# Expert weights in items of half the model width, and the upward product in two passes over the sub-blocks

## The chip, the cores and the metric

The kernel runs on one core of one Trainium2 chip. The metric is the device time of one execution in microseconds. An execution of the kernel before took 1574.47 us at the median of three runs (1566.2 to 1575.83).

## The reference

Two layers over 256 tokens of width 1024, batch 1, all in float32. Layer 0 is a mixer (spatial gating and a bidirectional state-space scan) and a dense SwiGLU. Layer 1 is latent attention and then the part that the change touches: a SwiGLU with 8 experts, of which each token takes its best two.

```
y_e(x) = (silu(x @ w1[e]) * (x @ w3[e])) @ w2[e]      # w1, w3: 1024 x 3584, w2: 3584 x 1024
y(x)   = gate_1 * y_e1(x) + gate_2 * y_e2(x)          # e1, e2: the two largest router logits
```

So there are 512 pairs of token and expert. Which expert gets how many is known only when the router has run. All 8 experts' weights, 352 MB, have to be read once.

## The kernel before, in words

**Sub-blocks.** The tokens of an expert are gathered into sub-blocks (subs) of 64 (`SUB`). An expert has 1 to 4 of them (`SUBS`), 15 at most in all (`UNITS`); the gathered, transposed activations of all subs lie in `hg`. With these inputs there are 11.

**The loop.** The inner width 3584 is cut into 7 chunks of 512 (`F_CHUNKS`). One pass of the expert loop is a pair: one chunk of two experts, A (side 0) and B (side 1). There are 4 pairs per chunk and 28 passes (`PAIRS`). The loop is a real one on every engine (`eng.Fori`); each engine reads from a plan how many subs A and B have (`n_a`, `n_b`, in `pair_of`, L341) and from where the counts of the semaphores go on (`base_a`, `base_b`). The work of subs 1 to 3 stands inside branches: `all_subs(eng, n, body)` writes `body(0)`, then `if n > 1: body(1); if n > 2: body(2); ...`, nested (`later_subs`, L355).

**Items.** A pair's weights come in six items of 2 MB (128 x 4096 floats), one per slot of the ring: slot 0 is A's w1, 1 A's w3, 2 B's w1, 3 B's w3, 4 A's w2, 5 B's w2. Each of the upward items holds all 1024 rows of 512 columns of one matrix. SyncE issues them in this order, 0 to 5, pair after pair (L418). Before each it waits until TensorE has freed that slot (`slot_used[m]`). It waits in order: nothing behind a waiting item is issued. TensorE waits for the landing at the first use of each item (`landed(m)`, L1710).

**TensorE's order in one pair.** `up_a(s)` for every sub of A: 16 matmul calls with w1 into the left half of a PSUM bank (`half(0, s, 0)`), then 16 with w3 into the right half. `up_b` does the same for B; after the first half of B's first sub it turns (transposes) the activations of all subs of A (`turn`, L1751), which ScalarE and VectorE have made meanwhile: SiLU of the left half (L771), times the right half (L1214). Then `down_a(s)`, 8 calls with A's w2 each (L1758), with the turns of B's first two subs in the middle of its first, then B's other turns, and `down_b(s)`. ScalarE copies each turned tile (L775). VectorE adds each downward result to `ye` (L1220). GpSimd copies the activations of the coming subs into `hg_now` (L474), side B once the previous pair's upward work is done and side A once this pair's A is.

**When slots come free.** The first matmul of a stage that follows the last use of an item signals it. Slots 0 and 1: the first matmuls of `up_b`. Slots 2 and 3: the first matmuls of `down_a`. Slot 4: the first of `down_b`. Slot 5: the first of the next pair's `up_a`.

**PSUM.** The eight banks are assigned by three tables. The upward results alternate between banks 0 and 1 for A and 2 and 0 for B, so that from the third sub on a sub waits for the product of an earlier one.

Of the kernel before, what the change touches and what calls it, by code (L numbers as in the profile page):

```python
# [15 lines left out]
ACT = mybir.ActivationFunctionType  # L16
AX = mybir.AxisListType

P = 128
D, T = 1024, 256  # L20
KD, TT = D // P, T // P
# [14 lines left out]
SUBS = T // SUB  # L36
# [51 lines left out]
def trunk(nc, x_in, keep_in, a_in, c_in, d_in, pre_in, moe_in, out, upto=4):  # L88
    ctx = ExitStack()
    with ctx:  # L90
# [269 lines left out]
        def all_subs(eng, n, body):  # L360
            body(0)
            later_subs(eng, n, body)

        UP_BANK = ((0, 1, 0, 1), (2, 0, 2, 0))
        TURN_BANK = (3, 4, 3, 4)
        DOWN_BANK = ((5, 6, 5, 6), (7, 5, 7, 5))

        def y_tile(m):  # L370
            return bank[m][:, 0:T]
# [134 lines left out]
        def _(eng):  # L506
# [239 lines left out]
            if upto == 4:  # L746

                for i in range(4):
                    eng.wait_ge(tok_mm, i + 1)
                    cut = slice((i % 2) * 512, (i % 2) * 512 + 512)  # L750
                    eng.activation(tok_hi[:, i // 2, cut], bank[i][:, :], ACT.Copy)
                    eng.activation(h_tok[:, i // 2, cut], bank[i][:, :], ACT.Copy).then_inc(tok_act, 1)
                eng.wait_ge(gdiff_ready, 1)
                eng.activation(gates[:, 1, :], gates[:, 0, :], ACT.Exp).then_inc(gexp_ready, 1)

                for a, b in HALVES:
                    for k in range(KD):
                        eng.wait_ge(hg_mm, KD * (a > 0) + k + 1)
                        eng.activation(hg[:, a:b, k, :], bank[k][:, 0:(b - a) * SUB].rearrange("p (a b) -> p a b", a=b - a), ACT.Copy)\
                            .then_inc(hg_act, 1)  # L760
                eng.wait_ge(rows_mm, 1)
                for i in range(2):
                    eng.activation(rows[:, 2 * i:2 * i + 2, :], bank[i].rearrange("p (a b) -> p a b", a=2), ACT.Copy)\
                        .then_inc(rows_act, 1)
                eng.wait_ge(plan_ready, 1)
                with eng.Fori(0, PAIRS) as b:
                    n_a, n_b, base_a, base_b = pair_of(eng, b)

                    def silu(side, base, s):
                        eng.wait_ge(e_up, base + (s + 2))  # L770
                        eng.activation(act_e[:, s, :], bank[UP_BANK[side][s]][:, 0:256], ACT.Silu).then_inc(e_silu, 1)  # L771

                    def turned(side, base, s):
                        eng.wait_ge(e_turned, base + (s + 1))
                        eng.activation(act_t[side][s], bank[TURN_BANK[s]][:, 0:256], ACT.Copy).then_inc(e_copied, 1)  # L775

                    all_subs(eng, n_a, lambda s: silu(0, base_a, s))
                    all_subs(eng, n_a, lambda s: turned(0, base_a, s))
                    all_subs(eng, n_b, lambda s: silu(1, base_b, s))
                    all_subs(eng, n_b, lambda s: turned(1, base_b, s))  # L780
                norm(4, True)
# [476 lines left out]
        def _(eng):  # L1258
# [403 lines left out]
            if upto == 4:  # L1662
# [44 lines left out]
                with eng.Fori(0, PAIRS) as b:  # L1707
                    n_a, n_b, base_a, base_b = pair_of(eng, b)
                    def landed(m):
                        eng.wait_ge(item_in[m], b * 16 + 16 * (USES[m] + 1))  # L1710

                    def piece(m, k):
                        return ring[:, m, :].rearrange("p (k n) -> p k n", k=k)

                    def half(side, s, which, freed=()):
                        w = piece(2 * side + which, KD)
                        if s == 0:
                            landed(2 * side + which)
                        for k in range(KD):
                            for j in range(2):  # L1720
                                ins = eng.matmul(bank[UP_BANK[side][s]][64 * j:64 * j + 64, 256 * which:256 * which + 256],  # L1721
                                                 hg_now[:, side, s, k, :], w[:, k, 256 * j:256 * j + 256],
                                                 start=k == 0, stop=k == KD - 1, tile_position=(0, 64 * j))
                                if k == 0 and j < len(freed):
                                    ins.then_inc(slot_used[freed[j]], 1)
                        return ins

                    def up_a(s):
                        eng.wait_ge(hg_ready, base_a + (s + 1))
                        if s == 0:  # L1730
                            eng.wait_ge(e_act, base_a + 1)
                        elif s >= 2:
                            eng.wait_ge(e_act, base_a + s)
                        half(0, s, 0, () if s else (5,))
                        half(0, s, 1).then_inc(e_up, 1)

                    def up_b(s):
                        eng.wait_ge(hg_ready, base_b + (s + 1))
                        if s:
                            eng.wait_ge(e_act, base_b + max(s, 1))  # L1740
                        half(1, s, 0, () if s else (0, 1))
                        if s == 0:
                            all_subs(eng, n_a, lambda r: turn(base_a, r))
                        half(1, s, 1).then_inc(e_up, 1)

                    def turn(base, s):
                        eng.wait_ge(e_act, base + (s + 2))
                        if s >= 2:
                            eng.wait_ge(e_copied, base + (s - 1))
                        for q in range(2):  # L1750
                            ins = eng.transpose(bank[TURN_BANK[s]][:, q * P:(q + 1) * P], act_e[:, s, q * P:(q + 1) * P], ident)  # L1751
                        ins.then_inc(e_turned, 1)

                    def down_half(side, s, ts, freed=()):
                        w = piece(4 + side, 4)
                        for t in ts:
                            for j in range(2):
                                ins = eng.matmul(bank[DOWN_BANK[side][s]][64 * j:64 * j + 64, :],  # L1758
                                                 act_t[side][s][:, (t % 2) * P + (t // 2) * 64:(t % 2) * P + (t // 2) * 64 + 64],
                                                 w[:, t, 512 * j:512 * j + 512], start=t == 0, stop=t == 3,  # L1760
                                                 tile_position=(0, 64 * j))
                                if t == 0 and j < len(freed):
                                    ins.then_inc(slot_used[freed[j]], 1)
                        return ins

                    def down_a(s):
                        eng.wait_ge(e_copied, base_a + (s + 1))
                        if s == 0:
                            eng.wait_ge(e_added, base_a + 1)
                            landed(4)  # L1770
                        elif s >= 2:
                            eng.wait_ge(e_added, base_a + s)
                        down_half(0, s, (0, 1), () if s else (2, 3))
                        if s == 0:
                            turn(base_b, 0)
                            later_subs(eng, n_b, lambda r: turn(base_b, r), 1, 2)
                        down_half(0, s, (2, 3)).then_inc(e_down, 1)

                    def down_b(s):
                        eng.wait_ge(e_copied, base_b + (s + 1))  # L1780
                        if s == 0:
                            landed(5)
                        else:
                            eng.wait_ge(e_added, base_b + s)
                        down_half(1, s, (0, 1, 2, 3), () if s else (4,)).then_inc(e_down, 1)

                    all_subs(eng, n_a, up_a)
                    all_subs(eng, n_b, up_b)
                    all_subs(eng, n_a, down_a)
                    later_subs(eng, n_b, lambda s: turn(base_b, s), 2)  # L1790
                    all_subs(eng, n_b, down_b)
                all_units = eng.value_load(total_int[0:1, 0:1], min_val=E_N * F_CHUNKS, max_val=UNITS * F_CHUNKS)
                eng.wait_ge(spread_ready, UNITS)
# [26 lines left out]
def layout(inp):  # L1820
# [115 lines left out]
    by_tile = a["moe_w2"][0].reshape(E_N, -1, 4, 2, P).transpose(0, 1, 3, 2, 4).reshape(E_N, -1, D)  # L1936
    for c in range(F_CHUNKS):
        for e in range(E_N):
            for n, which in enumerate(("w1", "w3")):
                moe[c, e // 2, 2 * (e % 2) + n] = tiles(a["moe_" + which][0][e][:, c * 512:(c + 1) * 512], 512)  # L1940
            moe[c, e // 2, 4 + e % 2] = tiles(by_tile[e, c * 512:(c + 1) * 512], D)
    moe = moe.reshape(PAIRS, MOE_SLOTS, P, ITEM)
    out["moe"] = moe
# [20 lines left out]
```

## Time and profile before

| | |
|---|---|
| median of the runs | 1574.47 us |
| the profiled execution | 1573.14 us |
| its span, first to last instruction | 1571.4 us |
| granted TensorE clock, mean | 0.964 |
| TensorE busy | 1412.2 us, 90% |
| VectorE, ScalarE, GpSimd busy | 26%, 20%, 5% |
| bytes moved by DMA | 466.40 MB, mean 297 GB/s |
| expert loop, first to last matmul | 645.6 to 1535.4 us |

A row of the profile's page names the line of the kernel, the engine, the operation and the tiles it writes and reads, then how often it ran, how long it was busy in all and on the average, and how long its engine stood idle just before it and what ended that. TensorE is told in two: PE the matmuls, PEld the loading of weights, which overlaps them; the instructions of its sequencer (branches, waits, register work) are told under PEldq. In float32 each matmul call of the kernel gives two matmuls and two weight loads. L1721 is the upward product, L1758 the downward one.

The loop is the larger part of the span. Ahead of it, up to 645 us, lie layer 0, the attention and the routing, which the change does not touch.

### The profile page before, as it was taken

The numbers are of one execution on the slowest core, as the hardware profiler recorded it, in microseconds if no ns is written. First come the engines' busy times: TensorE is split into PE (matmuls) and PEld (weight loads), VectorE is DVE, ScalarE is ACT, GpSimd is POOL, SyncE is SP. The second block draws the span as 40 slices with busy tenths as digits, with TensorE's granted clock in tenths as the row PEclk, the third lists the DMA queues.
The fourth block names the chain that finished last, engine by engine and source line by source line (L and its number), as shares of the span: only waits on it lengthen the run. The fifth ranks groups of instructions, "written<-read, shape, count | busy, mean of one in ns | idle before, by whom it ended". The sixth has DMA issues, their size and how long they took to land.

```text
span 1571.4 us, 29071 instructions
## 1 busy us (share of the span) xinstructions
PE 1412.2 (90%) x11756; PEld 945.5 (60%) x11757; DVE 413.5 (26%) x779; ACT 309.3 (20%) x541; POOL 82.9 (5%) x109
## 2 busy tenths in 40 slices
PE   4788768999988997998998999899899899899996
PEld 3675657999987576644554454555455455455455
DVE  5884125555422325033101010010011011010102
ACT  5732124333321223210011101011011101001101
POOL 0140000000000001200000000000000000000000
PEclk9999889999999897999999999999999999999998
DMA  9345665444375206499889989989989999998940
GB/s 373 130 168 209 248 262 215 161 161 166 151 305 226 96 0 270 161 372 428 375 354 429 406 354 429 407 354 431 427 360 403 430 384 377 427 408 355 428 205 28
DMA packets 33118, 466.40 MB, mean 297 GB/s; under 512 B 3680, under 2 KB 3808, under 8 KB 4256
## 3 DMA queue, kind: packets, MB, share of 16 engines
q1 hardware_dynamic: 32832, 464.56, 71.7%
q8 instruction: 49, 0.80, 0.2%
q0 software_dynamic: 224, 0.93, 0.2%
q14 instruction: 13, 0.11, 0.0%
HBM read 464.42 MB, written 1.05 MB: 296 GB/s over the span
## 4 chain that ended last, share of the span: by engine, by line
PE 72%; DMA 17%; DVE 6%; issue 2%; ACT 2%; DVEq 0%; SPq 0%; POOLq 0%; POOL 0%; PEldq 0%; ACTq 0%
PE psum L1721 24%; DMA ring<-in_moe 15%; PE psum L1758 14%; PE psum L1507 8%; PE psum L1524 4%; PE psum L1473 4%; PE psum L1390 2%; DMA ring<-in_pre 2%; PE psum L1278 2%; PE psum L1581 1%; PE psum L1548 1%; PE psum L1751 1%; PE psum L1799 1%; PE psum L1352 1%; PE psum L1694 1%
## 5 line engine op out<-in xcount | busy, mean ns | idle before, releaser
L1721 PE MATMUL psum<-ring 128*64 128x256 f32 x4928 | 549.9, 382 | 30.4 <-DMA ring<-in_moe 27.2
L1721 PEld LDWEIGHTS psum<-ring 128*64 128x64 f32 x4928 | 352.2, 138 | 229.1 <-DMA ring<-in_moe 39.4
L1214 DVE TENSOR_TENSOR arena<-arena,psum 128x256 f32<-128x256 f32 x77 | 32.4, 421 | 552.6 <-ACT arena L771 550.0
L771 ACT ACTIVATE arena<-psum 128x256 f32<-128x256 f32 x77 | 29.5, 383 | 583.8 <-PE psum L1721 583.8
L1220 DVE TENSOR_TENSOR arena<-arena,psum 128x512 f32 x77 | 53.0, 688 | 244.6 <-PE psum L1758 244.6
L1758 PE MATMUL psum<-ring,arena 128*64 128x512 f32 x448 | 107.4, 599 | 5.8 <-DMA ring<-in_moe 5.8
L1758 PE MATMUL psum<-ring,spread 128*64 128x512 f32 x448 | 101.5, 595 | 3.8 <-DMA ring<-in_moe 3.8
L1507 PE MATMUL psum<-sq_r,arena_r 128*128 128x256 f32 x352 | 99.2, 282 | 1.5 <-PE psum L1524 1.5
L1507 PE MATMUL psum<-h_r,arena_r 128*128 128x256 f32 x352 | 98.8, 281 | 0.0
L1507 PE MATMUL psum<-sq_r,ring_r 128*128 128x256 f32 x352 | 98.6, 280 | 0.0
L1036 DVE TENSOR_TENSOR ring_r<-ring,arena_r 128x1024 fp32r<-128x1024 f32 x66 | 77.0, 1221 | 64.8 <-ACT arena_r L678 64.6
L474 POOL COPY ring<-arena 128x512 f32 x77 | 46.0, 613 | 808.5 <-PE psum L1721 783.2
L678 ACT ACTIVATE arena_r<-ring 128x1024 fp32r<-128x1024 f32 x66 | 65.1, 1050 | 81.6 <-PE psum L1524 47.1
L1758 PEld LDWEIGHTS psum<-ring,spread 128*64 128x64 f32 x448 | 31.0, 137 | 66.8 <-issue 57.7
L1278 PE MATMUL psum<-ring,cs_rows 128*32 128x128 f32 x1536 | 52.3, 297 | 20.4 <-DVE mod L833 10.6
L1507 PEld LDWEIGHTS psum<-sq_r,arena_r 128*128 128x128 f32 x352 | 66.1, 188 | 2.5 <-issue 2.4
L1524 PE MATMUL psum<-arena_r 128*128 128x256 f32 x352 | 63.8, 282 | 2.9 <-PE psum L1507 2.9
L1507 PEld LDWEIGHTS psum<-sq_r,ring_r 128*128 128x128 f32 x352 | 66.3, 188 | 0.0
L1507 PEld LDWEIGHTS psum<-h_r,arena_r 128*128 128x128 f32 x352 | 66.1, 188 | 0.0
L1278 PEld LDWEIGHTS psum<-ring,cs_rows 128*32 128x32 f32 x1536 | 46.6, 120 | 26.0 <-issue 21.0
L1758 PEld LDWEIGHTS psum<-ring,arena 128*64 128x64 f32 x448 | 29.6, 136 | 47.8 <-issue 44.6
L1473 PE MATMUL psum<-h,ring 128*128 128x256 f32 x256 | 56.5, 381 | 0.7 <-DVE h L1120 0.5
(296 smaller groups left out, 1346.6 us busy)
## 6 DMA issues: line engine op xcount, KB each, us to landing
ring<-in_moe SPq DMA_DIRECT2D x168, 2048.0 KB, 13.5
ring<-in_pre SPq DMA_DIRECT2D x48, 2048.0 KB, 10.6
ring<-in_pre SPq DMA_DIRECT2D x5, 1024.0 KB, 5.0
ring<-in_pre SPq DMA_DIRECT2D x1, 1536.0 KB, 12.0
arena<-in_pa SPq DMA_DIRECT2D x1, 1154.0 KB, 5.6
x<-in_x SPq DMA_DIRECT2D x1, 1024.0 KB, 7.6
out<-h SPq DMA_DIRECT2D x1, 1024.0 KB, 3.9
ring<-in_pre SPq DMA_DIRECT2D x1, 768.0 KB, 8.5
```

The lines of the kernel that those rows point to most:

```text
L474: eng.tensor_copy(hg_now[:, side, s], hg[:, bass.ds(unit_at(start, s), 1)].rearrange("p a b c -> p (a b) c"))\
L678: eng.activation(hi_piece(f, n), w, ACT.Copy).then_inc(whi_ready, 1)
L1036: eng.tensor_tensor(ffn_piece(f, n, ring_r)[1], w, hi_piece(f, n).bitcast(F32), ALU.subtract).then_inc(wlo_ready, 1)
L1214: eng.tensor_tensor(act_e[:, s, :], act_e[:, s, :], bank[UP_BANK[side][s]][:, 256:512], ALU.mult)\
L1220: eng.tensor_tensor(own_y, own_y, bank[DOWN_BANK[side][s]], ALU.add).then_inc(e_added, 1)
L1278: ins = eng.matmul(ada_bank(a)[32 * j:32 * j + 32, 0:P], cs_rows[:, k, :], w[:, k, j * P:(j + 1) * P], start=k == 0, stop=k == KD - 1, til ...
L1390: ins = eng.matmul(bank[6 + m // 2][:, (m % 2) * T:(m % 2) * T + T], w[:, k, m * P:(m + 1) * P], h[:, k, :], start=k == 0, stop=k == KD - 1)
L1473: ins = eng.matmul(bank[base + t // 2][:, (t % 2) * T:(t % 2) * T + T], w[:, k, m * P:(m + 1) * P], src[:, k, :], start=k == 0, stop=k == ...
L1507: ins = eng.matmul(bank[f % 4][:, o:o + T], w[:, k, :], v[:, k, :], start=k == 0 and j == 0, stop=k == KD - 1 and j == 2)
L1524: ins = eng.matmul(bank[4 + m // 2][:, (m % 2) * T:(m % 2) * T + T], w[:, m * P:(m + 1) * P], v[:, f % 4, :], start=f == 0 and m % 2 == 0 ...
L1721: ins = eng.matmul(bank[UP_BANK[side][s]][64 * j:64 * j + 64, 256 * which:256 * which + 256], hg_now[:, side, s, k, :], w[:, k, 256 * j:25 ...
L1758: ins = eng.matmul(bank[DOWN_BANK[side][s]][64 * j:64 * j + 64, :], act_t[side][s][:, (t % 2) * P + (t // 2) * 64:(t % 2) * P + (t // 2) * ...
```

## The change

The four upward items of a pair are cut otherwise. In place of w1 and w3, each with all 1024 rows, an item now holds half of the rows (512) of both w1 and w3. Item 0 is the first half of A's rows, item 1 the second, items 2 and 3 the same for B. Bytes, slots, the order of issue and the downward items stay.

TensorE now makes a first pass over all subs of an expert with the first item (both w1 and w3, 32 calls' half), leaving each sub's sum open in a bank of its own, and then a second pass over all subs with the second item. So four banks are held for four subs, and the bank tables and the waits on `e_act`, `e_copied` and `e_added` change with that. Slot 0 is signalled by the first matmul of A's second pass, slot 1 by that of B's first, slot 2 by that of B's second, slot 3 by that of `down_a`; slots 4 and 5 as before.

How many subs are in the second pass depends on the count. It is written by `both_halves` inside the chain of branches of the first pass: after the first halves of sub s, either there is a further sub (go one deeper), or the second halves of subs 0 to s follow right there. The text holds the second half once for one sub, twice for two, three times for three and four times for four.

```diff
-        UP_BANK = ((0, 1, 0, 1), (2, 0, 2, 0))
-        TURN_BANK = (3, 4, 3, 4)
-        DOWN_BANK = ((5, 6, 5, 6), (7, 5, 7, 5))
+        UP_BANK = ((0, 1, 2, 3), (3, 2, 1, 0))
+        TURN_BANK = ((4, 5, 6, 7), (3, 2, 1, 0))
+        DOWN_BANK = ((4, 5, 4, 5), (6, 7, 6, 7))
...
-                    def half(side, s, which, freed=()):
-                        w = piece(2 * side + which, KD)
+                    def up(side, s, h, freed):
+
+                        m = 2 * side + h
                         if s == 0:
-                            landed(2 * side + which)
-                        for k in range(KD):
-                            for j in range(2):
...
+                            landed(m)
+                        w = ring[:, m, :].rearrange("p (k c n) -> p k c n", k=4, c=2)
+                        out = bank[UP_BANK[side][s]]
+                        for k in range(4):
+                            for which in range(2):
+                                for j in range(2):
+                                    ins = eng.matmul(out[64 * j:64 * j + 64, 256 * which:256 * which + 256],
+                                                     hg_now[:, side, s, 4 * h + k, :], w[:, k, which, 256 * j:256 * j + 256],
+                                                     start=h == 0 and k == 0 and which == 0, stop=h == 1 and k == 3,
+                                                     tile_position=(0, 64 * j), skip_group_check=True)
+                                    if s == 0 and k == 0 and which == 0 and j == 0:
+                                        ins.then_inc(slot_used[freed], 1)
+                        if h == 1:
+                            ins.then_inc(e_up, 1)
...
+                    def up_a(s, h):
+                        if h == 0:
+                            eng.wait_ge(hg_ready, base_a + (s + 1))
+                            if s == 0:
+                                eng.wait_ge(e_act, base_a + 1)
+                        up(0, s, h, 0 if h else 5)
+
+                    def up_b(s, h):
+                        if h == 0:
+                            eng.wait_ge(hg_ready, base_b + (s + 1))
+                            if s == 0:
+                                eng.wait_ge(e_act, base_a + ((n_a & 4) + 1))
+                            else:
+                                eng.wait_ge(e_act, base_b + 1)
+                        up(1, s, h, 2 if h else 1)
+                        if s == 0 and h == 0:
+                            eng.wait_ge(e_added, base_a + 1)
+                            all_subs(eng, n_a, lambda r: turn(0, base_a, r))
...
-                        down_half(0, s, (0, 1), () if s else (2, 3))
+                        down_half(0, s, (0, 1), () if s else (3,))
...
-                    all_subs(eng, n_a, up_a)
-                    all_subs(eng, n_b, up_b)
+                    def both_halves(n, body, s=0):
+
+                        body(s, 0)
+                        if s + 1 == SUBS:
+                            for r in range(SUBS):
+                                body(r, 1)
+                        else:
+                            with eng.If(n > s + 1):
+                                both_halves(n, body, s + 1)
+                            with eng.Else():
+                                for r in range(s + 1):
+                                    body(r, 1)
+
+                    both_halves(n_a, up_a)
+                    both_halves(n_b, up_b)
```

## Rows read from the trace of the kernel before

**Rows 1.** The page: span, engines, queue, chain, groups (busy us, mean ns, idle us before).

```profile
span 1571.4 us, 29071 instructions
...
PE 1412.2 (90%) x11756; PEld 945.5 (60%) x11757; DVE 413.5 (26%) x779; ACT 309.3 (20%) x541; POOL 82.9 (5%) x109
...
q8 instruction: 49, 0.80, 0.2%
...
PE psum L1721 24%; DMA ring<-in_moe 15%; PE psum L1758 14%; PE psum L1507 8%; PE psum L1524 4%; PE psum L1473 4%; PE psum L1390 2%; DMA ring<-in_pre 2%; PE psum L1278 2%; PE psum L1581 1%; PE psum L1548 1%; PE psum L1751 1%; PE psum L1799 1%; PE psum L1352 1%; PE psum L1694 1%
...
L1721 PE MATMUL psum<-ring 128*64 128x256 f32 x4928 | 549.9, 382 | 30.4 <-DMA ring<-in_moe 27.2
...
L1214 DVE TENSOR_TENSOR arena<-arena,psum 128x256 f32<-128x256 f32 x77 | 32.4, 421 | 552.6 <-ACT arena L771 550.0
L771 ACT ACTIVATE arena<-psum 128x256 f32<-128x256 f32 x77 | 29.5, 383 | 583.8 <-PE psum L1721 583.8
L1220 DVE TENSOR_TENSOR arena<-arena,psum 128x512 f32 x77 | 53.0, 688 | 244.6 <-PE psum L1758 244.6
```

**Rows 2.** One chunk: us, busy of PE, PEld, DVE, ACT, POOL; PEclk, DMA share, GB/s.

```profile
1209.86:1335.90 126.04, 119.79 (x904) 64.20 (x902) 12.19 (x22) 13.34 (x26) 6.57 (x11) 1.00 0.95 399
```

**Rows 3.** Timeline of TensorE, pairs of one chunk: start, us, instructions [idle before].

```profile
1189.14 10.53 PE L1721 MATMUL psum<-ring 128*64 128x256 f32 x96
...
1210.85 10.53 PE L1721 MATMUL psum<-ring 128*64 128x256 f32 x96
1221.31 0.44 PE L1751 MATMUL psum<-keep,arena 128*128 128x128 f32 x2
...
1236.14 3.67 PE L1721 MATMUL psum<-ring 128*64 128x256 f32 x32 [1.25 <-DMA ring<-in_moe]
1241.03 3.67 PE L1721 MATMUL psum<-ring 128*64 128x256 f32 x32 [1.22 <-DMA ring<-in_moe]
...
1283.13 10.53 PE L1721 MATMUL psum<-ring 128*64 128x256 f32 x96
1293.59 0.44 PE L1751 MATMUL psum<-keep,arena 128*128 128x128 f32 x2
...
1315.41 4.92 PE L1721 MATMUL psum<-ring 128*64 128x256 f32 x44
```

**Rows 4.** TensorE's waits for items, 1210 to 1336 us: us in total, times, longest.

```profile
PE psum L1721 <- DMA ring<-in_moe: 4.5, 4, 1.2
...
PE psum L1758 <- DMA ring<-in_moe: 1.7, 2, 1.1
```

**Rows 5.** SyncE: its waits for L1758 (whole span), its issues in the pair at 1283.13.

```profile
SPq L418 <- PE psum L1758: 424.4, 54, 21.4
...
L418 SPq DMA_DIRECT2D ring<-in_moe x2: 332/332/333, 1290.8 to 1291.4; - x2
...
DMA to landing us min/median/max: 7.6/9.7/11.8
...
L418 SPq DMA_DIRECT2D ring<-in_moe x2: 332/332/333, 1305.6 to 1306.2; - x2
```

**Rows 6.** DMA view by queue, first of 640 to 700 us, then of 700 to 1510 us.

```profile
q8 instruction: 6, 0.10, 0.7%
...
q1 hardware_dynamic: 22138, 322.38, 95.2%
```

**Rows 7.** Branches of the sub-block chains; TensorE's first pass; loop branch and plan load.

```profile
L355 PEldq COMPARE_BRANCH  x245: 65/208/1857, 650.5 to 1531.0; - x123
...
654.25 2.81 PE L1721 MATMUL psum<-ring 128*64 128x256 f32 x23 [0.48 <-issue]
...
L355 PEldq COMPARE_BRANCH  x1: 208/208/208, 1219.2 to 1219.2; - x1
...
L1707 PEldq COMPARE_BRANCH  x1: 209/209/209, 1279.2 to 1279.2; - x1
...
L1710 PEldq FUSED_REGOPS  x1: 37/37/37, 1280.5 to 1280.5; - x1
```

More of the change, by code:

```diff
@@ L774, in turned @@
                         eng.wait_ge(e_turned, base + (s + 1))
-                        eng.activation(act_t[side][s], bank[TURN_BANK[s]][:, 0:256], ACT.Copy).then_inc(e_copied, 1)
+                        eng.activation(act_t[side][s], bank[TURN_BANK[side][s]][:, 0:256], ACT.Copy).then_inc(e_copied, 1)
                     all_subs(eng, n_a, lambda s: silu(0, base_a, s))
@@ L1710, in landed @@
                         eng.wait_ge(item_in[m], b * 16 + 16 * (USES[m] + 1))
-                    def piece(m, k):
-                        return ring[:, m, :].rearrange("p (k n) -> p k n", k=k)
-                    def half(side, s, which, freed=()):
-                        w = piece(2 * side + which, KD)
+                    def up(side, s, h, freed):
+                        m = 2 * side + h
                         if s == 0:
-                            landed(2 * side + which)
-                        for k in range(KD):
-                            for j in range(2):
[L1721 to L1744, printed above, removed]
@@ L1746, in turn @@
-                    def turn(base, s):
+                            landed(m)
[10 more added lines that the diff above has]
+                                        ins.then_inc(slot_used[freed], 1)
@@ L1747, in turn @@
+                    def turn(side, base, s):
                         eng.wait_ge(e_act, base + (s + 2))
-                        if s >= 2:
-                            eng.wait_ge(e_copied, base + (s - 1))
                         for q in range(2):
-                            ins = eng.transpose(bank[TURN_BANK[s]][:, q * P:(q + 1) * P], act_e[:, s, q * P:(q + 1) * P], ident)
+                            ins = eng.transpose(bank[TURN_BANK[side][s]][:, q * P:(q + 1) * P], act_e[:, s, q * P:(q + 1) * P], ident)
@@ L1752, in turn @@
                         ins.then_inc(e_turned, 1)
                     def down_half(side, s, ts, freed=()):
-                        w = piece(4 + side, 4)
+                        w = ring[:, 4 + side, :].rearrange("p (k n) -> p k n", k=4)
                         for t in ts:
@@ L1772, in down_a @@
                             eng.wait_ge(e_added, base_a + s)
-                        down_half(0, s, (0, 1), () if s else (2, 3))
+                        down_half(0, s, (0, 1), () if s else (3,))
                         if s == 0:
-                            turn(base_b, 0)
-                            later_subs(eng, n_b, lambda r: turn(base_b, r), 1, 2)
+                            turn(1, base_b, 0)
+                            later_subs(eng, n_b, lambda r: turn(1, base_b, r), 1, 2)
                         down_half(0, s, (2, 3)).then_inc(e_down, 1)
@@ L1785, in down_b @@
                         down_half(1, s, (0, 1, 2, 3), () if s else (4,)).then_inc(e_down, 1)
-                    all_subs(eng, n_a, up_a)
-                    all_subs(eng, n_b, up_b)
+                    def both_halves(n, body, s=0):
[11 more added lines that the diff above has]
+                    both_halves(n_b, up_b)
                     all_subs(eng, n_a, down_a)
-                    later_subs(eng, n_b, lambda s: turn(base_b, s), 2)
+                    later_subs(eng, n_b, lambda s: turn(1, base_b, s), 2)
                     all_subs(eng, n_b, down_b)
@@ L1938, in layout @@
         for e in range(E_N):
-            for n, which in enumerate(("w1", "w3")):
-                moe[c, e // 2, 2 * (e % 2) + n] = tiles(a["moe_" + which][0][e][:, c * 512:(c + 1) * 512], 512)
+            both = np.stack([a["moe_" + n][0][e][:, c * 512:(c + 1) * 512].reshape(KD, P, 512) for n in ("w1", "w3")], axis=1)
+            for hf in range(2):
+                moe[c, e // 2, 2 * (e % 2) + hf] = both[4 * hf:4 * hf + 4].transpose(2, 0, 1, 3).reshape(P, -1)
             moe[c, e // 2, 4 + e % 2] = tiles(by_tile[e, c * 512:(c + 1) * 512], D)
```

## The prediction

> **What bounds it now.** I read the profile from the outside in. The page [rows 1] gives the span and says that TensorE is busy 90% of it; the chain of waits puts 24% on the upward matmuls (L1721), 14% on the downward ones (L1758) and 15% on the landing of expert items. Nearly all of those landings lie in the expert loop, some 890 us of the span. There TensorE and the weight stream are nearly level: one chunk of four pairs takes 126.0 us with a DMA share of 0.95 [rows 2].
>
> The timeline of TensorE shows one chunk instruction by instruction [rows 3]. In every pair, expert A has one sub-block (96 matmuls, 64 of A and 32 of B, then two transposes) and B has 2, 1, 1 or 3. An unstalled pair (1,2) takes 1315.41 - 1283.13 = 32.28 us. A pair (1,1) takes 21.7 us (1210.85 - 1189.14). The pair (1,3) would take 21.7 + 2 x 10.6, about 43 us. Four pairs are thus 118.8 us of TensorE work. The rest, 7.3 us, is six waits for items, 4.5 + 1.7 = 6.2 us [rows 4], and some 0.17 at each for the modelled end of the matmul before it. Inside this starved run starts are 4.89 us apart (1236.14, 1241.03, both behind a wait): the pace at which items land. 24 items at 4.88 are 117.1 us, so the stream stands idle for 9 us of each chunk and TensorE starves later for lack of them.
>
> Where does it idle? SyncE's waits in the loop [rows 5] are all for slots that TensorE frees. In the pair (1,2) that starts at 1283.13, the next pair's items 0 and 1 are issued at 1290.8 and items 2 and 3 only at 1305.6, when down_a has started. A fresh transfer needs 7.6 us: items land at 1298.4 and 1303.3, and the next at 1313.2. That one gap is 5.0 us of idle stream.
>
> **The change, step by step.**
>
> (1) Earlier release. Each half-sub is 32 matmuls, 3.49 us [rows 3]. Slot 0 is now freed after the first halves of A (3.5 us earlier), slot 1 at the start of B (unchanged), slot 2 at the start of B's second halves (in the pair (1,2) at 1283.13 + 6.98 + 0.37 + 2 x 3.49 = 1297.5 instead of 1305.6), slot 3 still at down_a. So in place of items 2, 3, 4 and 5, items 3, 4 and 5 wait behind down_a: item 2 lands right behind item 1, item 3 takes the place that item 2 had (1313.2 for 1318.1). The stream gains one item, 4.9 us per chunk, and TensorE's starved stretch shrinks by that: 7.3 to 2.4 us. Over 7 chunks: **-34 us**. All of it is the ceiling of this step's mechanism; the ceiling of any release order is 7 x 7.3 = 51 us.
>
> (2) Later need. B's w-items are needed one h0 pass apart (3.5 us times n_b instead of 3.5): only the pair (1,3) gains, inside the 7.3 already counted. 0.
>
> (3) The matmuls. Same count and shape, order changed between w1 and w3 columns. The mean stays 382 ns [rows 1]. 0; no row excludes a few us either way.
>
> (4) New waits. The turn of A waits for the last add of the previous pair, which ends about 0.7 us after its matmuls (688 ns [rows 1]), ten us before the turn. up_b(1) waits for A's products (0.38 + 0.42 us [rows 1]), which 3.49 + 0.37 us of matmuls cover. The products of B come 3.5 us apart instead of 7.0, the last at the same moment. If such a cover were gone, each would cost about 1 us a pair. 0.
>
> (5) The code. Each matmul call in this kernel gives two matmuls and two weight loads (4928 = 77 subs x 64, for 32 calls). A sub is 164 instructions: 77 x 164 = 12,628 of the 23,513 that the page counts on TensorE [rows 1]. The rest, 10,885, and the loop's own text, 8 subs x 164 = 1,312 and some 95 waits and branches, were brought in 49 instruction packets of 16 KB: about 250 instructions a packet. So the loop's text is 5.6 packets. The DMA view shows 6 of them in the first pass and a bit, and none in the 810 us after that [rows 6]: today's loop stays in TensorE's instruction memory. The change writes A's and B's second halves out 1 + 2 + 3 + 4 times each, 10 instead of 4, 12 more halves of 64 instructions: 2,175 instructions, 8.6 packets, lying across 9 or 10. The trace of before does not show whether that many stay. If they don't, some come anew in each of 28 passes.
>
> The Trainium skill has a rule for that: its page "Runtime: NRT & Kernel Launch", section "Instruction fetch mechanics", gives TensorE 128 KiB, 2048 instructions, in 16 KiB blocks, and says that a taken branch to a target outside what is loaded waits for a DMA. By it today's loop fits, the trace agrees (16 KB packets, none in the steady loop), and the new one does not. No run here shows the limit itself.
>
> What is a missing block worth? Branches of the loop take 208 ns at the median, and one took **1857 ns**, in the first pass [rows 7]: the lower price. The upper one: TensorE stood at 654.25 with nothing to wait for, 3.8 us after the branch at 650.5, the earliest in that row [rows 7]. Take the middle, 2.8 us. The sequencer has cover: it takes the loop's branch at 1279.2 [rows 7], 3.9 us ahead of the first matmul of the next pair at 1283.13 [rows 3], and loading the plan and the first waits keep it up to 1280.5, 1.3 us. At the least two blocks come anew (those that first and last blocks push out), one after the other at the loop's head: 2 x 1.86 + 1.3 - 3.9 = 1.1 us per pair; with 2.8 each **3.0 us**; with 3.8 each 5.0. If the two forward jumps miss as well (over A's block of 768 instructions and over B's, where the sequencer is 2.1 us ahead: branch 1219.2, transposes 1221.31), another 1.7 each: 8.4. Below: nothing, if all stays loaded. I take 3.0, since two blocks are the fewest by which such a loop can miss and 2.8 lies between the only two rows.
>
> Any such stall comes on top of TensorE's own 118.8, and eats the waits for items first: a chunk is 118.8 + 4 x 3.0 = 130.8 against 126.1. **Sum:** 7 x 4.7 = +33 us on the profiled execution's own 1573.1 us, which stands 1.3 below the median shown: 1606 us. The point from which the code decides is 1.8 us per pair (7.3 / 4).
>
> **Rivals.**
> (F) The forecast, instruction blocks refetched at more than 2.4 us a pair: 1606, from 1590 to 1662 (5.0 us a pair), with every jump missing 1573 + 7 x (33.6 - 7.3) = 1757. For it: the size of the text, the 1857 ns. Against: that branch ran while blocks were first loaded. Chance 0.46.
> (G) The other side: the blocks stay, or are hidden by the 3.9 us of lead. Then step (1) alone counts: 1573 - 34 = 1539, up to 1552 with 0.5 us a pair. It decides below about 1 us a pair. For it: 27 passes without one packet, and a first pass that took 6 packets with only about 1 us of TensorE's time lost. Chance 0.32.
> (H) Refetched but half hidden, 1 to 2.4 us: 1552 to 1590, about 1573. Chance 0.17.
> (I) The stream gains nothing: SyncE takes slots in order, and items 3 to 5 still wait behind down_a, down_b and the next pair's up_a. Then the lead of item 2 is lost again at item 3 and only slot 0's 3.5 us in some chunks remain, with the code for free: 1565. Against it: items 3 to 5 follow at the 4.9 us pace of [rows 3]. Chance 0.05.
>
> A measurement of this kernel can tell about 1% from no change: 1558.7 to 1590.2. Faster: G with a share of H, 0.34. Same: 0.19. Slower: 0.47. The range reaches from G (1539, less 3 for the clock of the first chunk) to F's upper price for two blocks: 1536 to 1665; left out are every jump missing, about 1 in 10, and a better release than counted. F's own range is 1590 to 1665.
>
> **What would show it.** Instruction packets of TensorE's queue: 52 or 53 in all (G), or 2 to 9 more for each pass, 100 to 300 (F, H). TensorE's idle time released by "issue" ahead of L1721 at pair starts. Branches over 1 us in numbers, those of L1707 above all. Chunk period: 121 (G), about 131 (F). Waits of L1721 and L1758 for items should fall from 6.2 us per chunk to 2.4 or less in both. SyncE's wait for L1758's slots should shrink to that of items 3 to 5. I am wrong if the packets stay near 52, if they come but their branches stay under 2 us, or if a chunk still waits over 5 us for items.

## The result, and the profile after

The changed kernel takes **1841.92 us** (median of 4 runs, 1840.35 to 1844.45), against 1572.99 us of the kernel before (4 runs). The ratio is 1.172, with a 95% interval of 1.168 to 1.176: it is slower by 269 us. The forecast was slower by 33 us (1606 us), with a range up to 1665 us.

The page of the changed kernel, lines that answer to [rows 1] (busy us, mean ns, idle us before and what ended it):

```profile
span 1840.7 us, 29162 instructions
...
PE 1496.3 (81%) x11756; PEld 985.0 (54%) x11757; DVE 412.7 (22%) x779; ACT 309.5 (17%) x541; POOL 83.1 (5%) x109
...
q8 instruction: 219, 3.59, 0.9%
...
PE 78%; issue 14%; DVE 4%; DMA 2%; ACT 1%; POOLq 0%; SPq 0%; POOL 0%; DVEq 0%; PEldq 0%; ACTq 0%
...
L1722 PE MATMUL psum<-ring 128*64 128x256 f32 x4928 | 639.5, 423 | 233.2 <-issue 233.1
```

Four things are to be seen. TensorE's instruction queue moved 219 packets instead of 49. "issue", time in which an engine waits for nothing that the profile shows, has 14% of the chain. The upward matmuls, as many as before, stand idle for 233.2 us, all but 0.1 us of it behind "issue"; before it was 30.4 us, nearly all behind items. And they are busy for 639.5 us instead of 549.9, 423 ns each instead of 382.

Where it happens is plain in TensorE's timeline of one pair (1,1) (start, us, instructions, idle time before), its branches in the whole run, and the granted clock around two of its gaps (us, busy time of PE, PEld, DVE, ACT, POOL, clock, DMA share, GB/s):

```profile
1038.32 3.62 PE L1722 MATMUL psum<-ring 128*64 128x256 f32 x32
1045.79 8.81 PE L1722 MATMUL psum<-ring 128*64 128x256 f32 x64 [3.85 <-issue]
1054.53 0.44 PE L1753 MATMUL psum<-keep,arena 128*128 128x128 f32 x2
1059.25 5.36 PE L1722 MATMUL psum<-ring 128*64 128x256 f32 x32 [4.28 <-issue]
1064.43 1.89 PE L1760 MATMUL psum<-ring,arena 128*64 128x512 f32 x8
```

```profile
L1796 PEldq COMPARE_BRANCH  x77: 68/1410/6731, 643.2 to 1777.1; - x77
...
L1707 PEldq COMPARE_BRANCH  x28: 67/5800/8794, 679.5 to 1800.8; - x28
```

```profile
1038.32:1041.94 3.62, 3.62 (x34) 2.15 (x30) 0.69 (x1) 0.00 (x0) 0.00 (x0) 1.00 1.01 425
1041.94:1045.79 3.85, 0.00 (x2) 0.01 (x1) 0.00 (x0) 0.00 (x0) 0.00 (x0) 1.00 1.02 430
...
1045.79:1049.80 4.01, 4.01 (x22) 2.48 (x24) 0.00 (x0) 0.00 (x0) 0.00 (x0) 0.57 1.03 433
```

The two gaps stand exactly where the alternative parts are jumped to: after A's first halves (32 matmuls), and after B's first halves and the turns. Both jumps are the branches of L1796. The third place is the loop's own branch, L1707. 55 branches of the run last over 4 us, where those of before take 208 ns at the median [rows 7]: 34 of L1796, 17 of L1707 and 4 of L355. After such a gap TensorE runs on a lower granted clock: at 0.57 of full speed on the average of the 4 us that follow 3.85 us without a matmul, close to the lower of its two levels (1.2 of 2.4 GHz). Behind the second gap 32 matmuls take 5.36 us; ahead of the first they took 3.62.

So the loss adds up from four terms: 233.2 - 30.4 = +202.8 us of idle time before the upward matmuls, 639.5 - 549.9 = +89.6 us at the lower clock, -9.6 us of waits for items before the downward ones, and -8.6 us that the turns of before waited for VectorE's products in the first chunk. The sum is +274, and the spans differ by 269.3. Of the 5 us left, 3.9 lie ahead of the loop, which starts at 641.7 us instead of 645.6.

### The profile page after: what moved, and what is told of

The parts are those of the page before. It is cut to its first block, busy times and chain, and to the rows that moved or that the text cites. A ratio compares the mean times of both kernels' runs of the same rounds, so it can differ in the third digit from the quotient of the medians.

```text
span 1840.7 us, 29162 instructions
## 1 busy us (share of the span) xinstructions
PE 1496.3 (81%) x11756; PEld 985.0 (54%) x11757; DVE 412.7 (22%) x779; ACT 309.5 (17%) x541; POOL 83.1 (5%) x109
## 4 chain that ended last, share of the span: by engine, by line
PE 78%; issue 14%; DVE 4%; DMA 2%; ACT 1%; POOLq 0%; SPq 0%; POOL 0%; DVEq 0%; PEldq 0%; ACTq 0%
PE psum L1722 35%; PE psum L1760 15%; PE psum L1507 7%; PE psum L1524 3%; PE psum L1473 3%; PE psum L1390 2%; PE psum L1753 1%; PE psum L1581 1%; PE psum L1278 1%; DMA ring<-in_pre 1%; PE psum L1548 1%; PE psum L1814 1%; PE psum L1694 1%; PE psum L1352 1%; PE psum L1268 1%
## 5 line engine op out<-in xcount | busy, mean ns | idle before, releaser
L1722 PE MATMUL psum<-ring 128*64 128x256 f32 x4928 | 639.5, 423 | 233.2 <-issue 233.1
L1722 PEld LDWEIGHTS psum<-ring 128*64 128x64 f32 x4928 | 393.6, 153 | 481.7 <-issue 345.8
L1524 PEld LDWEIGHTS psum<-arena_r 128*128 128x128 f32 x352 | 54.1, 189 | 3.8 <-issue 3.8
```

Of the source, the lines that this page charges most:

```text
L1524: ins = eng.matmul(bank[4 + m // 2][:, (m % 2) * T:(m % 2) * T + T], w[:, m * P:(m + 1) * P], v[:, f % 4, :], start=f == 0 and m % 2 == 0 ...
L1722: ins = eng.matmul(out[64 * j:64 * j + 64, 256 * which:256 * which + 256], hg_now[:, side, s, 4 * h + k, :], w[:, k, which, 256 * j:256 * ...
```

## The experiments

**The theory** after the traces: the text of the loop no longer stays in TensorE's instruction memory, and each jump to a block that is missing stops TensorE. **The rival**: the new order of the matmuls, four sums left open in PSUM, or the new waits. "Instructions" and "blocks" below are counted in the built programs; a block is one packet, 256 instructions. "Packets" are those of TensorE's instruction queue. All kernels below compute the whole.

**The same work, its text shortened.**

```diff
-                    both_halves(n_a, up_a)
-                    both_halves(n_b, up_b)
+                    all_subs(eng, n_a, lambda s: up_a(s, 0))
+                    all_subs(eng, n_a, lambda s: up_a(s, 1))
+                    all_subs(eng, n_b, lambda s: up_b(s, 0))
+                    all_subs(eng, n_b, lambda s: up_b(s, 1))
```

> The changed kernel with the second halves of both experts written once, in a branch chain of their own behind that of the first halves. Items, order of the matmuls, banks, waits and releases are those of the change; the loop's text on TensorE is 1,418 instructions instead of 2,190. Theory (instruction blocks are fetched again in each pass because the text is too long): 49 instruction packets on TensorE's queue, no branch over 2 us in the steady loop, and step (1) of the prediction shows alone: about 1540 us (1530 to 1555), TensorE waiting 2.4 us or less per chunk for items. Rival (the new order of the matmuls, the four open sums or the new waits cost the time): it stays slow, 1750 us or more.

Measured: 1551.84 us against 1571.09, ratio 0.986 (0.984 to 0.989). 49 packets, no branch of the steady loop over 0.5 us. The page's line for the upward matmuls:

```profile
L1722 PE MATMUL psum<-ring 128*64 128x256 f32 x4928 | 551.7, 383 | 24.0 <-DMA ring<-in_moe 17.1
```

383 ns each, and 6.6 us behind "issue" in the whole run, all of it before 700 us: order, banks and waits of the change cost nothing that this run shows. The rival is out, and this version beats both kernels. Its gain of 19 us is smaller than the 34 of step (1), and a chunk still waits some 2.8 us for items, where at most 2.4 were expected.

**Where that gain comes from.** The first edit frees slot 2 late again, the second slot 0:

```diff
-                        up(1, s, h, 2 if h else 1)
+                        up(1, s, h, None if h else 1)
...
-                        down_half(0, s, (0, 1), () if s else (3,))
+                        down_half(0, s, (0, 1), () if s else (2, 3))
```

> As e1_compact, but slot 2 is freed at the first matmul of down_a together with slot 3, as before the change. Theory (the 4.9 us per chunk come from item 2's earlier release): the gain of e1_compact goes, about 1570 us (1563 to 1575), 6 to 7 us of waits for items per chunk. Rival (the gain comes from slot 0's release or from the later need of the second item): it stays within 8 us of e1_compact.

```diff
-                        up(0, s, h, 0 if h else 5)
+                        up(0, s, h, () if h else (5,))
...
-                        up(1, s, h, 2 if h else 1)
+                        up(1, s, h, (2,) if h else (0, 1))
```

> e1_compact with slot 0 freed at the first matmul of B together with slot 1, as before the change, and slot 2 still early. Theory (item 2 gives the lead, item 0's 3.5 us are not on the path): within 3 us of e1_compact, 1552 us. Rival (slot 0's earlier release gives the part of the gain that e2_late2 kept, 6 us): 1558 us.

Measured: with slot 2 late 1565.14 us, ratio 0.9955 (0.9939 to 0.9972); with slot 0 late 1560.68 us, 0.9935 (0.9919 to 0.9952). So slot 2 is worth 13 us of e1_compact's 19, and slot 0 some 3 to 9 us (3 and 6 against e5_pad140 and e6_pad180, which were measured together with it, 9 against e1_compact). The expectation that slot 0 was off the path was wrong. With slot 2 late the time was as expected, but a chunk waits 5.1 us for items, not 6 to 7.

TensorE's waits for items between 820 and 1460 us (us in total, times, longest), before and in e1_compact:

```profile
PE psum L1721 <- DMA ring<-in_moe: 22.7, 20, 1.2
PE psum L1758 <- DMA ring<-in_moe: 8.1, 10, 1.1
```

```profile
PE psum L1722 <- DMA ring<-in_moe: 14.7, 13, 1.2
```

Half of the starvation is gone, 30.8 to 14.7 us in some five chunks, and a chunk falls from 126.2 to 122.5 us.

**One expert's text at a time.** The same edit for A alone leaves B's alternative parts; for B alone, A's. The two texts are equally long, 1,805 and 1,804 instructions.

> The change with A's second halves in a chain of their own and only B's as alternative parts in the chain of branches: 1,805 instructions in the loop, 8 blocks of 256. Theory (what counts is whether the whole text stays loaded): if 1,805 still stay, as e1_compact, about 1540 us with 49 or 50 packets beyond nothing; if the block fetched ahead is one too many, some misses of 6 us at the loop's branch, up to 1540 + 28 x 4 = 1650 us. Rival (jumps over long untaken parts cost in themselves, loaded or not): half the loss of the change, about 1690 us.

> The mirror of e3_nest_b: A's second halves as alternative parts inside its chain of branches, B's in a chain of their own. The text is as long (1,804 instructions against 1,805) and ends in the same block. Since A has one sub in every pass, one jump passes over blocks 42 end to 44 and what is executed and fetched ahead is blocks 41, 42, 44 to 49: 8. Theory D (what counts are the blocks fetched, not the text): few or no misses, 1555 to 1580 us. Theory E (the whole text must fit): as e3_nest_b, 1713 us.

Measured: with B's parts left 1712.65 us, ratio 1.087 (1.081 to 1.094); with A's left **1552.37 us**, 0.987 (0.986 to 0.989). The packets, first of the one, then of the other:

```profile
q8 instruction: 160, 2.62, 0.6%
```

```profile
q8 instruction: 49, 0.80, 0.2%
```

So the length of the text does not decide. A has one sub in every pass of these inputs; its parts for more, 768 instructions, are jumped over each time, and with them one of the nine blocks that the loop would otherwise need drops out of what is fetched (the first block jumped over is still fetched ahead, and the jump ends within the last). B has 1, 2 or 3, and different passes need different blocks. The expectation for e3_nest_b had bounded it at 1650; it was 63 us more, nearer to the 1690 of its rival, by which a jump over a long untaken part costs in itself. That rival falls with e11_nest_a, where A's jump is as long as in the change and costs nothing once eight blocks are enough.

**Text that is never executed.**

```diff
                     all_subs(eng, n_a, up_a)
+                    with eng.If(n_a > SUBS + 1):
+                        for r in range(192):
+                            eng.matmul(bank[UP_BANK[0][0]][0:64, 0:256], hg_now[:, 0, 0, 0, :], ring[:, 0, 0:256],
+                                       start=True, stop=True, tile_position=(0, 0))
                     all_subs(eng, n_b, up_b)
```

> The kernel before, with 192 matmul calls (768 instructions) behind a branch that is never taken, between A's and B's upward work; nothing of them is executed. 2,179 instructions in the loop. Theory: the same work as before becomes slower by the fetches alone, 100 to 250 us, with 100 to 200 packets on TensorE's queue and one or two branches of 5 to 8 us in most passes. Rival (the change's own order, banks or waits cost the time): 1573 us, within 5.

Measured: 2069.17 us, ratio 1.319 (1.314 to 1.324), and 321 packets. The kernel before, with no instruction more to execute than a branch, loses nearly twice what the change lost. The mechanism is shown; its price (100 to 250 us) and the packets (100 to 200) had again been put too low.

**Where the limit lies.** The same padding in e1_compact, between A's and B's work, with 35, 45 and 65 calls, and in two of them calls ahead of the loop that shift it:

```diff
                 eng.sem_inc(e_up, 1)
+                for r in range(33):
+                    eng.matmul(bank[0][:, 0:P], ones[:, :], ident, start=True, stop=True)
```

> e1_compact with 35 matmul calls (140 instructions) behind a branch in the loop that is never taken: 1,561 instructions, from 41.84 to 47.93 in blocks of 256 counted from the start of TensorE's text less 29 (where the first passes of the traces fetch): it touches 7 blocks. Theory A (a loop stays loaded while its 7 blocks and the one fetched ahead make no more than 8): as e1_compact, 1552 us within 6, and 49 or 50 packets. Theory B (any text beyond about 1,420 instructions misses): over 1600 us.

> The same with 45 calls (180 instructions): 1,601 instructions, from 41.84 to 48.09, 8 blocks. Theory A: with 40 instructions more than e5_pad140, none of them executed, the loop's branch misses in many passes: 2 to 6 packets more per pass, 50 to 150 us more, 1600 to 1700 us. Theory C (the limit is 2,048 instructions of text, wherever it lies): as e5_pad140.

> e6_pad180 with 11 matmul calls more ahead of the loop (44 instructions, executed once, about 2 us): the same 1,601 instructions now lie from 42.01 to 48.26, 7 blocks. Theory A: the misses go again, 1554 us within 6. Theory B or one that counts instructions: as e6_pad180.

Measured: 1557.32, 1554.37 and 1555.52 us (ratios 0.9916, 0.9904 and 0.9905, each within 0.002), 49, 49 and 50 packets. The step at e6_pad180 did not come: I had the blocks' boundaries 44 to 88 instructions too early (29 instructions behind a multiple of 256, where the packets put them 73 to 117 behind), and so the loop lay in seven blocks in all three. e7_pad180_shift thereby tells nothing about the shift. The counts of packets gave the boundaries anew.

> e6_pad180 did not miss. The packets' totals (49 with 12,873 instructions of text, 50 with 12,917) put the blocks' boundaries 73 to 117 instructions later than taken there, so its loop lay in 7 blocks after all, 41 to 47. This one has 65 calls (260 instructions, never executed) in the same place: 1,681 instructions from block 41 to at least 48.05, 8 blocks, 9 with the one ahead. Theory D (TensorE keeps the last 8 blocks fetched): misses in nearly every pass, 4 to 9 packets per pass, 1620 to 1800 us. Theory C (2,048 instructions stay, wherever they lie): 1555 us.

> e9_pad260 with 33 matmul calls more ahead of the loop (132 instructions, executed once, some 5 us): the same 1,681 instructions now lie in blocks 42 to 48, 7 of them. Theory D: no misses in the steady loop, 1560 us within 6. A theory that counts instructions says the same time as e9_pad260.

Measured: **2067.95 us**, ratio 1.317 (1.313 to 1.322), far above the 1800 of the expectation, and with the same text 132 instructions further on **1563.05 us**, 0.994 (0.993 to 0.996). The packets, the loop's branch and the upward matmuls of e9_pad260:

```profile
q8 instruction: 293, 4.80, 1.0%
...
L1707 PEldq COMPARE_BRANCH  x28: 67/7417/8915, 681.6 to 2027.0; - x28
...
L1722 PE MATMUL psum<-ring 128*64 128x256 f32 x4928 | 711.6, 447 | 383.4 <-issue 383.4
```

and the packets of e10_pad260_shift:

```profile
q8 instruction: 50, 0.82, 0.2%
```

(293 - 50) / 27 is 9.0 packets in each further pass: the loop lies in 8 blocks, the one ahead of its end is fetched too, and with nine needed of a memory that keeps eight each pass fetches all nine. Shifted, it lies in 7 and fetches nothing. This fits every run: 7 + 1 blocks in the kernel before and e1_compact to e7_pad180_shift, 8 fetched out of 9 in e11_nest_a, 9 in e3_nest_b, not all in each pass, (160 - 50) / 27 = 4.1, 10 in e4_pad768 (11 less one that is jumped over), (321 - 52) / 27 = 10.0 per pass, and 10 with the change, not all in each pass, (219 - 51) / 27 = 6.2.

**Does the sequencer's lead hide a fetch?** e9_pad260 with one wait more:

```diff
                     all_subs(eng, n_b, down_b)
+                    eng.wait_ge(e_down, base_b + n_b)
```

> e9_pad260 with one wait more at the end of the loop's body: TensorE's sequencer waits until its own downward matmuls of this pair are done before it takes the loop's branch. So it loses its lead of 3.8 us there. Theory (a missing block is asked for only once the queued matmuls are done, whatever the lead): the loop's branch falls from 7.4 to about 3.7 us, TensorE's idle time at it stays within 1 us of e9_pad260's 5.7, and the time is at most 30 us more, 2070 to 2100 us. Rival (the fetch itself takes 7.4 us at that place and the lead hides 3.8 of it): the branch still takes about 7.4 us, the idle time grows by 3.8, and the time by some 27 x 3.8 = 103 us, about 2170 us.

Measured: 2096.65 us, 29 us more than e9_pad260. The loop's branch:

```profile
L1707 PEldq COMPARE_BRANCH  x28: 67/5340/6442, 683.3 to 2059.7; - x28
```

It fell from 7.4 to 5.3 us; the theory had said 3.7, the rival 7.4. TensorE's idle time at the pair's start grew from 5.7 to 7.2 us (medians), and the time lies in the theory's range. Taking 3.8 us of lead away thus costs 1.5 us: more than half of the lead is worth nothing.

The packets' own times tell more. In the changed kernel the first packet inside a long branch starts 3.6 us after the branch at L1796, where the sequencer is 2.3 us ahead, and 3.35 us after it at L1707, where it is 3.9 ahead (medians of 34 and 17). So a fetch does not wait for the end of the queued matmuls: at L1707 it starts 0.3 us before it (median), in the four long branches of L355 1.8 us before it. A packet takes 1 us, and the branch ends 1.4 to 1.6 us after the last of them has landed. At L1796 there is mostly one, at L1707 always two, and so the branches take 6.1 and 7.4 us. In e12_drained, with nothing queued, the first packet starts 1.1 us after the loop's branch, against 3.3 in e9_pad260. TensorE's gap is what the lead leaves of the branch: 6.1 - 2.3 = 3.8 against 3.95 us (median of 34) at L1796, and 7.4 - 3.9 + 1.3 for the loading of the plan = 4.8 against 5.0 (17) at L1707. Neither story holds alone, and why a packet starts some 2 us later when matmuls are queued was not settled.

## Why the prediction was wrong, step by step

**(1) Earlier release, -34 us.** Right in kind, too large: -19 us by e1_compact. Half-way the working held (item 2's release gives the larger part), but slot 0's release is needed too, and the gain is 3.7 us per chunk, not 4.9. What it missed, in part at least, is the stream's own pace. The 4.88 us per item were read in the starved run; with them 24 items are 117.1 us and the stream idles for 9 us of a chunk. One steady chunk of e1_compact, columns as in [rows 2]:

```profile
1105.90:1228.50 122.60, 120.16 (x912) 64.76 (x908) 12.20 (x22) 13.34 (x26) 6.58 (x11) 1.00 0.99 412
```

The DMA share has risen from 0.95 to 0.99, the rate only from 399 to 412 GB/s, and an item takes 122.6 / 24 = 5.1 us. So little slack is left in the stream. SyncE still waits for the slots of items 3, 4 and 5; how much of the last 3.7 us is theirs, and how much the pace of the stream, was not separated. The first chunk, in the two profiles, took 138.2 us instead of 132.8, with a gap of 3.55 us in its first pass where blocks are first fetched. Six chunks at 3.7 us less and that first one make 22 - 5 = 17 us; from its first to its last matmul the loop became 17.4 us shorter (889.8 to 872.4 us).

**(2) to (4), nothing.** (3) and (4) were right: 383 ns a matmul and no new wait in e1_compact. The downward waits for items are gone as well. No run tests (2) by itself.

**(5) The code.** That the text would be fetched again was right, and the packets per pass (6.2) lay inside the 2 to 9 named. The failed step is the price of it, 3.0 us per pair. It was 202.8 + 89.6 = 292 us on 28 pairs, 10.4 us per pair, or 11.5 with the waits for items that it swallowed (233.2 + 89.6 = 323 us). By terms:
- The loop's head, 3.0 forecast. It was 92.9 / 28 = 3.3 us per pair. That is luck: 17 of the 27 returns missed, not all, and each cost 5.0 us (median), not 3.0.
- The forward jumps, taken as loaded, at nothing; "two blocks are the fewest" was no reason that only two would miss. They were 34 of the 55 long branches, and TensorE's gaps behind L1796 make 136 us, 4.9 per pair. This is the largest term that the sum left out.
- The fetch. 1.86 us was the branch at 665.6 us, but its packet had already started, at 665.0. The upper 3.8 us was no fetch: TensorE was still at its first matmuls for most of it, and stood idle for 0.48 us [rows 7], and the branch at 650.5 took 390 ns. A jump to a block whose packet has not started takes the sequencer 6.1 us at L1796. Subtracting the lead was right, as the gaps above show.
- The clock. It had no term at all: 89.6 / 28 = 3.2 us per pair.

After the fact the sum comes out: 3.3 + 4.9 + 3.2 = 11.4 us per pair, 28 times = 319, less the 51 us of waits for items that a stall eats, is +268, against 269 measured.

**The rule of the Trainium skill.** "Runtime: NRT & Kernel Launch", section "Instruction fetch mechanics", gives TensorE 128 KiB, and says that a taken branch to a target outside the current two-page window waits for a DMA. The packets agree with the size: 8 blocks of 16 KB. They do not agree with a window of two: in e11_nest_a the jump of L1796, over 768 instructions, took 216 ns in every steady pass. And the rule of thumb that I drew, that 2,048 instructions fit, is not what the runs show: 1,681 did not fit in one place and did in another, and 1,804 fitted where a jump left one block out. "Advanced Engine Details and Errata", section "ISA Cache", speaks of only two lines of 16 KB; the loop of e6_pad180, 1,601 instructions and so over seven blocks, ran with 49 packets in all, as many as the kernel before, and the measurement decides.

**The chances.** The sign came from (F), 0.46. The range ended at two missing blocks at the upper row's price; the case of every jump missing stood in the text at 1757 us, with 8.4 us per pair, and outside the range. Its idle time is what was measured, 233.2 / 28 = 8.3 us per pair. It was still 85 us short of what came, which is about the clock's 89.6.

## What to carry to other kernels

Before text is multiplied inside a loop on TensorE, count the 256-instruction blocks that a pass executes or runs into, plus one ahead: up to eight cost nothing here, a ninth cost some 500 us where every pass needed it (e9_pad260) and 142 where only some did (e3_nest_b). Look at the packets of the instruction queue first when a change that moves no work gets slower behind "issue"; writing the alternatives once cured it (e1_compact), and so did shifting by half a block a loop that then touched one block less (e10_pad260_shift). Where a stall of 4 us is priced, the lower clock after it belongs in the sum.

## What was not expected of the hardware

260 instructions that are never executed cost 516 us (e9_pad260 against e1_compact), and 132 more ahead of the loop brought 505 of them back. In the changed kernel a branch of TensorE's sequencer takes 65 to 77 ns when not taken, mostly 208 ns when taken to a loaded block, and 5 to 9 us to one that is missing. With matmuls queued, the packet of a missing block starts 2.7 to 3.6 us after the branch (medians of three lines); with none queued it started after 1.1 (e12_drained).
